# FFN gates made token by token in pairs, and the centre tap of the convolution on ScalarE

## What was changed

- Gates are made for two tiles at once with h2 as the stationary operand, tokens on partitions, 24 products of 256 columns for a pair; ScalarE copies them out of PSUM (`gate_tokens`) and TensorE turns each back (`turn_gates`). The copy and sum of the two halves (`gate_rest`, `gate_sum`) are gone.
- TensorE's order for a pair p is now gate pair, `down(2p-2)`, turns, `down(2p-1)`, `a(2p+2)`, `a(2p+3)`. The `a` tiles have four banks and the gates two of their own, six in all; x1 turned is copied to SBUF to free its banks. There are 8 slots for split FFN tiles instead of 7.
- The centre tap with the bias is an activation on ScalarE (`middle`), ahead of the other eight.
- The order of the splits on all three engines follows, with the share by `by_pool`.
- In the norm ahead of the FFN, the diagonal is made by ScalarE, and intermediates are held in PSUM. Some orders at head 0 and at the merge move.

```diff
 N_EDGE = 2 * NROW + 2
 WS = 4
-FS = 7
+FS = 8
...
-STEPS = {0: {}, 1: {("k", 0): ("turn -1",), ("k", 2): ("outer -1",), ("q", 0): ("out0 -1", "out1 -1", "norm -1")},
+STEPS = {0: {}, 1: {("k", 1): ("turn -1",), ("q", 0): ("outer -1",), ("o", 0): ("out0 -1", "out1 -1", "norm -1")},
          2: {("k", 0): ("turn_h -2",), **EVEN}}
...
-            add(("d", f - 1), entries=0)
-    add(("d", FT - 1), entries=0)
+    def add_gates(p):
+        for q in range(2):
+            tile["g", 2 * p + q], entry["g", 2 * p + q] = len(last) + q, add.entries
+        last.extend([add.entries] * 2)
+        add.entries += 1
+    for f in range(3):
+        add(("a", f))
+    add_gates(0)
+    add(("a", 3))
+    for p in range(1, FT // 2):
+        add_gates(p)
+        for f in range(2 * p - 2, 2 * p):
+            add(("d", f), entries=0)
+        if p + 1 < FT // 2:
+            for f in range(2 * p + 2, 2 * p + 4):
+                add(("a", f))
+    for f in range(FT - 2, FT):
+        add(("d", f), entries=0)
...
     if n >= TILE["a", 0]:
-        if n <= TILE["a", 2]:
-            return n in (TILE["a", 0], TILE["g", 0])
-        return n == TILE["d", FT - 1] or (n - TILE["a", 0]) % 3 != 2
+        if n < TILE["d", 0]:
+            return n not in (TILE["a", 1], TILE["g", 0], TILE["g", 3])
+        return n == TILE["d", FT - 1] or (n - TILE["a", 0]) % 3 != 1
     if TILE["v", 0] <= n < TILE["mgm", 3]:
-        return True
+        return n != TILE["v", 0] + 1
     return n == TILE["c", 0] or n > TILE["b", 0] and n % 2 == 0
...
                              start=True, stop=True)
                 ins.then_inc(row5_full, 1)
-            def turn_x1():
-
-                for j in range(KT):
-                    if j == KT // 2:
-                        pe.wait_ge(r2_taken, 1)
-                    ins = nc.tensor.transpose(ps[:, B_S + j // 4, (j % 4) * P:(j % 4 + 1) * P],
+            def turn_x1(half):
+
+                need(pe, x1_kept, half)
+                for j in range(4 * half, 4 * half + 4):
+                    ins = nc.tensor.transpose(ps[:, 3, (j % 4) * P:(j % 4 + 1) * P],
                                               x1[:, j, GRID:GRID + OWN], ident[:, :])
                 ins.then_inc(x1_turned, 1)
             gate_row()
             pe.wait_ge(diag_ready, 1)
             mm(ps[:, B_G, 0:WIN], ones[:, :], diag[:, :, :], start=True, stop=True).then_inc(r2_spread, 1)
-            turn_x1()
+            turn_x1(0)
             def down(f):
                 n = TILE["d", f]
                 weights(n)
-                pe.wait_ge(*drained(ENTRY["g", f]))
+                pe.wait_ge(hidden_freed, f + 1)
                 if f == 0:
                     pe.wait_ge(row5_ready, 1)
                 for half in range(2):
                 if f < FT - 1:
...
+            def hidden_tiles(*fs, ready=None):
+
+                for f in fs:
+                    weights(TILE["a", f])
+                    need(pe, hidden_freed, f - 3)
+                    if f == 3:
+                        pe.wait_ge(x1_kept, 2)
                 for k in range(KT):
                     if ready:
                         pe.wait_ge(ready, k + 1)
-                    for part, _, f in parts:
-                        ins = part(f, k)
+                    for f in fs:
+                        ins = products(hidden(f)[:, 0:WIN], (tile(TILE["a", f], k), (h2_hi[:, k, :], h2_lo[:, k, :])),
+                                       k == 0, k == KT - 1)
                         if k == KT - 1:
                             ins.then_inc(full, 1)
-
-            ffn_tiles([(hidden_part, "a", 0), (hidden_part, "a", 1), (gate_part, "g", 0)], h2_lo_ready)
-            for f in range(1, FT):
-                if f + 1 < FT:
-                    ffn_tiles([(hidden_part, "a", f + 1)])
-                ffn_tiles([(gate_part, "g", f)])
-                down(f - 1)
+            def gate_pair(p):
+
+                n = TILE["g", 2 * p]
+                weights(n)
+                weights(n + 1)
+                need(pe, u_ready, 2 * p - 2)
+                at = (n - TILE["a", 0]) % FS
+                own = slice(GRID, GRID + OWN)
+                for k in range(KT):
+                    two = [f[:, at:at + 2, k, :] for f in (f_hi, f_lo)]
+                    ins = products(gates_bank(p)[:, 0:2 * OWN], ((h2_hi[:, k, own], h2_lo[:, k, own]), two), k == 0, k == KT - 1)
+                ins.then_inc(full, 1)
+
+            def turn_gates(p):
+
+                pe.wait_ge(g_tok_ready, p + 1)
+                for q in range(2):
+                    ins = nc.tensor.transpose(turned_gate(2 * p + q), g_tok[:, q * OWN:(q + 1) * OWN], ident[:, :])
+                ins.then_inc(g_turned, 1)
+
+
+            hidden_tiles(0, 1, 2, ready=h2_lo_ready)
+            turn_x1(1)
+            gate_pair(0)
+            hidden_tiles(3)
+            turn_gates(0)
+            for p in range(1, FT // 2):
+                gate_pair(p)
+                down(2 * p - 2)
+                turn_gates(p)
+                down(2 * p - 1)
+                if p + 1 < FT // 2:
+                    hidden_tiles(2 * p + 2)
+                    hidden_tiles(2 * p + 3)
+            down(FT - 2)
             down(FT - 1)
...
+                if j == 0:
+                    weigh_tile(SUMS - 1)
...
-            hi_split(TILE["g", 0])
+            hi_split(TILE["a", 2])
+            act.wait_ge(r2_ready, 1)
+            for b in range(NB):
+                ins = nc.scalar.mul(diag[:, b, :], ident[:, :], mean2[:, 1, b:b + 1])
+            ins.then_inc(diag_ready, 1)
             for k in range(KT):
                 act.wait_ge(h2_ready, k + 1)
                 nc.scalar.copy(h2_hi[:, k, :], h2[:, k % 2, :]).then_inc(h2_hi_ready, 1)
+                if k == 2:
+                    act.wait_ge(x1_turned, 1)
+                    nc.scalar.copy(x1_tok[:, halves[0]], ps[:, 3, :]).then_inc(x1_kept, 1)
                 if k in SPLIT_BESIDE:
                     hi_split(TILE[SPLIT_BESIDE[k]])
...
+            def middle(f):
+
+                act.wait_ge(full, ENTRY["a", f] + 1)
+                need(act, conv_done, f - 1)
+                fn(cv_a[:, f % 2, :], hidden(f)[:, GRID:GRID + OWN], ACT.Identity, scale=par[:, FFW + 4 * FT + f:FFW + 4 * FT + f + 1],
+                   bias=par[:, FFB + f:FFB + f + 1]).then_inc(mid_ready, 1)
+
+            def gelu(f):
+                act.wait_ge(conv_done, f + 1)
+                need(act, u_ready, f - 1)
+                fn(gl[:, f % 2, :], cv[:, f % 2, :], ACT.Gelu_apprx_tanh).then_inc(gelu_ready, 1)
...
+            def gate_tokens(p):
+
+                act.wait_ge(full, ENTRY["g", 2 * p] + 1)
+                need(act, g_turned, p)
+                nc.scalar.copy(g_tok[:, :], gates_bank(p)[:, 0:2 * OWN]).then_inc(g_tok_ready, 1)
+
+
+            middle(0)
+            act.wait_ge(x1_turned, 2)
+            nc.scalar.copy(x1_tok[:, halves[1]], ps[:, 3, :]).then_inc(x1_kept, 1)
+            act.wait_ge(row5_full, 1)
+            nc.scalar.copy(gate5row[:, :], ps[:, B_T:B_T + 2, :].rearrange("p b n -> p (b n)")).then_inc(row5_ready, 1)
+            for n in range(TILE["a", 3] + 1, TILE["d", 0]):
+                hi_split(n)
+            middle(1)
+            gate_tokens(0)
+            n = TILE["d", 0]
+            gelu(0)
             for f in range(FT):
-                gate_rest(f)
-                if f + 3 < FT:
-                    hi_split(TILE["a", f + 3])
-                elif f + 2 == FT:
-                    hi_split(TILE["d", f + 1])
-                if f == 0:
-                    gelu(0)
                 u_round(f)
+                hi_split(n)
                 if f + 2 < FT:
-                    hi_split(TILE["g", f + 2])
-                    hi_split(TILE["d", f + 1])
+                    middle(f + 2)
+                hi_split(n + 1)
+                if f % 2 == 0 and f + 2 < FT:
+                    gate_tokens(f // 2 + 1)
+                hi_split(n + 2)
+                n += 3
                 if f + 1 < FT:
                     gelu(f + 1)
...
-                    weighted_values(0)
...
+                    if g == 0:
+                        weighted_values(0)
...
+                if j == KT - 1:
+                    lo_split(TILE["a", 1])
...
-            dve.wait_ge(r2_ready, 1)
-            vec.tensor_tensor(diag[:, :, :], ident[:, :].unsqueeze(1).broadcast_to([P, NB, P]),
-                              mean2[:, 1, :].unsqueeze(2).broadcast_to([P, NB, P]), ALU.mult).then_inc(diag_ready, 1)
-            lo_split(TILE["a", 1])
...
+            spread = ps[:, B_G, 0:WIN]
             dve.wait_ge(r2_spread, 1)
-            vec.tensor_tensor(r2[:, :], ps[:, B_G, 0:WIN], wmask[:, :], ALU.mult).then_inc(r2_taken, 1)
-            dve.wait_ge(r2_taken, 1)
+            chain.step(vec.tensor_tensor(spread, spread, wmask[:, :], ALU.mult))
             for k in range(KT):
                 need(dve, h2_ready, k - 1)
```

(153 more changed lines are left out.)

## What the kernel has to compute

```python
def _conv_ffn(h, w_up, conv_w, conv_b, w_down, rows):
    u = h @ w_up
    a, g = u[..., :FF_HIDDEN], u[..., FF_HIDDEN:]      # FF_HIDDEN = 2816, D_MODEL = 1024
    ...
    a = _conv2d_3x3(a, conv_w, conv_b, rows)
    return (jax.nn.gelu(a, approximate=True) * g) @ w_down

x = x + mod_x[:, 2] * y_x                              # from the token mixer
hx = _modulate(x, norm2_g[l], mod_x[:, 3], mod_x[:, 4])
x = x + mod_x[:, 5] * _conv_ffn(hx, w_up[l], ff_conv_w[l], ff_conv_b[l], w_down[l], rows)
return _rmsnorm(x, final_g)
```

## Where the time went without the edit

| what | value |
|---|---|
| time, median of 3 runs | 794.07 us (792.69 to 795.61) |
| the profiled execution's own time | 794.27 us |
| its span on the slowest core (core 1) | 792.7 us |
| spans of the 8 cores | 783.9 to 792.7 us |
| 664 to 780 us (FFN): TensorE, VectorE, ScalarE, GpSimd busy | 115.89, 110.34, 70.34, 93.25 of 116.00 us |
| cast of one FFN weight tile on ScalarE, mean | 1,053 ns |
| split of one FFN weight tile on VectorE, mean from 660 to 780 us; on GpSimd, mean | 2,194 to 2,232 ns; 2,433 ns |
| gate product on VectorE (L1707), its rounding on ScalarE (L1168), its low half on VectorE (L1668), means | 296, 267, 292 ns |

### Its profile

How to read it: one execution, slowest core, us unless ns; L and a number is a source line. 1 busy time by engine, 2 the same in 40 slices (tenths; PEclk the granted TensorE clock), 3 DMA queues, 4 the chain that set the end, 5 groups by cost and what they waited for, 6 DMA issues and landing times.

```text
span 792.7 us, 17119 instructions; the slowest of 8 cores (783.9 to 792.7 us)
## 1 busy us (share of the span) xinstructions
PE 732.6 (92%) x5434; PEld 694.6 (88%) x5434; DVE 525.9 (66%) x1044; ACT 425.3 (54%) x903; POOL 364.4 (46%) x363
## 2 busy tenths in 40 slices
PE   4788999998996999999999999998997969999995
PEld 3687999998985989989999989988997859999994
DVE  3577887420378676457754685458467688999996
ACT  5577653443544466546474565637435335666653
POOL 1025356555046255045323335046255457878873
PEclk9778999999998999999999999999999979999999
DMA  8976344645233764352345444231564446888850
GB/s 258 310 241 204 114 161 160 214 159 190 81 107 32 51 206 115 107 134 80 94 146 74 115 137 130 85 129 56 184 178 170 150 171 199 275 274 264 264 189 27
DMA packets 37783, 123.60 MB, mean 156 GB/s; under 512 B 4476, under 2 KB 8752, under 8 KB 37696
## 3 DMA queue, kind: packets, MB, share of 16 engines
q1 hardware_dynamic: 37088, 120.83, 50.5%
q0 software_dynamic: 544, 1.65, 0.9%
q10 hardware_dynamic: 64, 0.03, 0.0%
HBM read 121.94 MB, written 0.56 MB: 155 GB/s over the span
## 4 chain that ended last, share of the span: by engine, by line
PE 57%; DVE 17%; issue 11%; DMA 6%; ACT 4%; POOL 3%; DVEq 1%; SPq 0%; ACTq 0%; POOLq 0%
PE ps L556 15%; PE ps L558 15%; PE ps L557 15%; DMA w_raw<-in_wts 6%; PE ps L731 4%; DVE f_lo L1217 3%; DVE cv_a L1680 2%; POOL w_lo L1761 2%; ACT w_hi L912 1%; PE ps L626 1%; DVE cv_b L1680 1%; PE ps L742 1%; PE ps L715 1%; PE ps L721 1%; DVE w_lo L1217 1%
## 5 line engine op out<-in xcount | busy, mean ns | idle before, releaser
L1761 POOL TENSOR_TENSOR w_lo<-w_raw,w_hi 128x256 fp32r<-128x256 f32 x252 | 223.1, 917 | 287.0 <-ACT w_hi L912 287.0
L556 PE MATMUL ps<-h_hi,w_hi 128*128 128x256 f32 (+2 forms) x640 | 201.9, 316 | 4.5 <-POOL w_lo L1761 3.8
L557 PE MATMUL ps<-h_lo,w_hi 128*128 128x256 f32 (+2 forms) x640 | 197.1, 308 | 0.0
L558 PE MATMUL ps<-h_hi,w_lo 128*128 128x256 f32 (+2 forms) x640 | 197.0, 308 | 0.0
L912 ACT CAST w_hi<-w_raw 128x1024 fp32r<-128x1024 f32 x110 | 114.3, 1046 | 41.1 <-DMA w_raw<-in_wts 26.0
L556 PEld LDWEIGHTS ps<-h_hi,w_hi 128*128 128x128 f32 x640 | 122.9, 192 | 11.2 <-issue 5.6
L557 PEld LDWEIGHTS ps<-h_lo,w_hi 128*128 128x128 f32 x640 | 123.0, 192 | 5.5
L558 PEld LDWEIGHTS ps<-h_hi,w_lo 128*128 128x128 f32 x640 | 122.8, 192 | 5.7
L1217 DVE TENSOR_TENSOR w_lo<-w_raw,w_hi 128x1024 fp32r<-128x1024 f32 x47 | 61.5, 1310 | 42.1 <-ACT w_hi L912 41.4
L919 ACT ACTIVATE w_raw<-w_raw,cs 128x128 f32<-128x128 f32 x256 | 78.3, 393 | 3.6 <-DMA w_raw<-in_wts 3.6
L556 PE MATMUL ps<-w_hi,h_hi 128*128 128x256 f32 x240 | 67.8, 283 | 0.0
(11 more groups left out here) (291 smaller groups left out, 1799.8 us busy)
## 6 DMA issues: line engine op xcount, KB each, us to landing
w_raw<-in_wts SPq DMA_DIRECT2D x179, 512.0 KB, 4.7
f_raw<-in_wts SPq DMA_DIRECT2D x32, 512.0 KB, 4.9
x_in<-in_x SPq DMA_DIRECT2D x4, 512.0 KB, 7.0
x_in<-in_x SPq DMA_DIRECT2D x1, 2048.0 KB, 11.0
m_bc<-m_rows SPq DMA_DIRECT2D x16, 128.0 KB, 9.8
a_bc<-a_rows SPq DMA_DIRECT2D x16, 128.0 KB, 12.7
x_in<-in_ctx SPq DMA_DIRECT2D x1, 1024.0 KB, 7.1
x_win<-in_x POOLq DMA_DIRECT2D x1, 1024.0 KB, 11.2
```

The source lines that it names most:

```text
L556: mm(dst, s_hi, m_hi, start=first, stop=False)
L557: mm(dst, s_hi, m_lo, start=False, stop=False)
L558: return mm(dst, s_lo, m_hi, start=False, stop=last)
L1761: ins = gp.tensor_tensor(slots(n)[1][:, part], gates_raw(n)[:, part], slots(n)[0][:, part].bitcast(F32), ALU.subtract)
```

## Expected

The prediction took a wait chain through ScalarE and VectorE in each gate pair, not TensorE's work alone, to bound the FFN: 794 + 20 (pairs) + 4 (end) - 4 (diagonal) - 2 (head 0) = 812 us, 8 in 10 between 798 and 830.

## Measured

The kernel now needs 4.0% more time.

| | before | after |
|---|---|---|
| time, median | 793.38 us (792.36 to 795.61) | 825.79 us (821.27 to 828.84) |
| ratio, 95% interval | | 1.0404, 1.0380 to 1.0428 |
| span of the profiled core | 792.7 us (core 1) | 823.5 us (core 7) |
| mean of the 8 cores: start to the sums of the FFN's norm | 629.4 | 634.9 |
| from there to the first gelu | 27.0 | 23.9 |

Some executions take some per cent longer than the others of the same kernel, at a lower clock on one die or both; the times and ratios in this document are of the others only. The four stretches are read from one profiled execution each; they add up to 788.0 and 818.5 us, the means of the cores' spans. 26.6 of the 30.5 us lie between the first and the last gelu, 5.5 ahead of the FFN, and the norm gives 3.0 back.

A forecast was written before the change was run, and what follows sets the result against it.

The forecast's parts named there:

- The price of a pair: FFN loop: a wait chain of 4.2 to 4.5 us makes a gate pair take 13.95 us against 11.9.
- a risk on the slow side: FFN: gaps in each pair may bring back the granted clock of 0.68 seen where TensorE had gaps; not in the sum.
- the loop: FFN, ten gate pairs at 13.95 us against 11.9 each: plus 20 us.
- The head: Moves in the order of work at head 0: may give 1 or 2 us, counted as minus 2.
- The norm and the gate products: Diagonal in the FFN's norm moved to ScalarE: minus 4 us; a gate pair costs TensorE 2.73 us against 3.54.
- The end: End of the FFN pipeline: products of the last two gates come after both convolutions, adding about 4 us.
- What TensorE saved: FFN: by TensorE alone a gate pair takes about 11.4 us against 11.9.
- The strongest rival of the forecast: FFN: ScalarE and VectorE run far enough ahead that the chain costs TensorE nothing; about 784 us; any faster result 0.11.

## Looking back

### Why the change is slower, and where the prediction was right and wrong

**Main cause, shown.** The FFN got an order in which TensorE waits for itself. On ScalarE the copy of a gate pair, which waits for TensorE's gate products, stands ahead of the cast of a weight tile; VectorE splits that tile and only then multiplies the gate of the pair before; TensorE's next down products wait for that. The chain took 4.18 us from the end of the gate products, TensorE had 1.8 us of work in that time, and it stood for 2.41 us in nearly every pair. With the cast put ahead of the copy, the stop was 0.60 us and the kernel took 801.72 us; with the copy put behind the rounding of the product, it took 792.17 us, against 825.79 for the change and 793.2 for the kernel before. From 645 to 823 us these stops added up to 27.0 us with the change and 8.6 and 2.7 in the two others. The gates by tokens, the turns, the six banks and the tap on ScalarE were the same in all three.

The Trainium skill, page "PSUM — Partial Sum Buffer", section "Engine vs sequencer instructions", says that ScalarE's and VectorE's queues are "strict FIFO". The trace agrees: ScalarE stood for 4.04 us at the copy with a cast, a gelu and a rounding behind it.

**The price of a pair: right.** Forecast was a chain of 4.2 to 4.5 us and a period of 13.95 us against 11.9. The chain was 4.18, and the periods at full clock were 13.8 to 14.4 us, against 12.0 in the kernel before.

**The size: short, since the clock was left out of the sum.** The forecast was 812 us, with the clock told as a risk on the slow side. On the profiled core the down products behind the stop began at 687.43, 701.83, 717.26, 731.39, 745.21, 759.34, 774.77, 790.05 and 805.47 us: periods of 14.4, 15.4, 14.1, 13.8, 14.1, 15.4, 15.3 and 15.4. In the long ones products of 256 columns start 0.21 us apart for a while (704.35, 704.56, 704.78), in the others 0.11 us: the lower of the two levels, 1.2 GHz, for some 3 us behind a stop. That is about 1.3 us more in half of the pairs, an estimate of 6 us over ten. The granted clock of the stretch was 0.94, 1.00 in the kernel before and 0.99 with the copy put behind the rounding. So the loop was mis-sized, at plus 20 us where first to last gelu took 26.6.

**The head: wrong sign.** The moves at head 0 were forecast to give 1 or 2 us, with no row behind it; made alone they cost 6.1 us, 4.0 to 8.2 (798.20 beside 793.22, ratio 1.0077). One of them does it: the turn, outer product, outputs and norm of head 0 come one or two items later, the last two behind the o tile of head 1. There they stand behind a weight load that ScalarE waits for (13.1 us on the profiled core), and TensorE stops for 11.8 to 17.2 us where it stopped for 7.6. Alone, that move cost 7.2 us (800.94 beside 793.85, ratio 1.0091), and the o tile came no later than before; the other moves without it gave 4.8 us (789.51 beside 793.85, ratio 0.9940) and cut the stop to 4.9 us. The 5.5 us by which the norm of the FFN began later is one execution against one: in those of the moves alone, of the copy put behind the rounding and of the cast put ahead of the copy it began 1.7, 3.0 and 3.5 us later.

**The norm and the gate products: right.** Making the diagonal on ScalarE was to give 4 us: the wait fell from 4.41 to 0.23 us, and the stretch from the norm to the first gelu is 3.0 us shorter. That the diagonal does it is read from the wait; no run changed it alone. A gate pair was to cost 2.73 us in place of 3.54, and did. The Trainium skill, page "TensorE: Matmul & The Clock Gate", section "LDWEIGHTS (loading the stationary operand)", gives columns / 1.2 ns for a load of the stationary operand, by which an estimate for 128 columns is 107 ns. The trace agrees: in the gate tile before, eight pairs of a product of 256 columns and one of 128 took 1.77 us, 0.221 a pair, and a product of 256 columns takes 0.114 us, which leaves 0.107 for the short one, nearly as much as for the long one.

**The end: too large.** That the products of the last two gates come after both convolutions was to add 4 us. From the last gelu to the end the change took 1.4 us more than before, and 0.1 more with the copy put behind the rounding.

**What TensorE saved did not become time even without the stops.** By TensorE alone a pair would cost 11.4 us, and first to last gelu fall by about 5 us; with the copy put behind the rounding it fell by 1.9 us. GpSimd was busy for 109 of 116 us there, two splits for each f at 2.9 us each, and TensorE's largest wait was for it (3.9 us), so the new limit is probably that engine. This is read from its busy time and TensorE's waits; no run gave GpSimd less work. That kernel still has the moves at head 0, which cost 6.1 us by themselves; an estimate without them is 786 us, and no run had both.

**Sum.** Forecast: pairs +20, end +4, norm -4, head -2: +18. Measured, mean of the cores: first to last gelu +26.6, end +1.4, norm -3.0, ahead of the FFN +5.5: +30.5. The 12.5 us between the two are 6.6 of the loop, 7.5 of the head and 1.0 of the norm, less 2.6 of the end. The strongest rival of the forecast, that the engines run far enough ahead for the chain to cost nothing, is out: however far ahead ScalarE is, it waits for the gate pair at the copy.

### What to carry to other kernels

When a long product is made in one piece for two steps, find where its consumer stands in each engine's list, and follow what stands behind it: if TensorE's next need is behind it, put the consumer after that need. Price such a loop by the chain from the end of the product to the next need, less what TensorE has to do meanwhile, and add what the clock takes behind each stop. Once a stop is gone, look at which engine is busy all the time before counting on the saved products.

### What the runs showed of the hardware

- With the change TensorE stood for 2.4 us once in about 14 us, and it ran at the lower level for some 3 us behind four of eight such stops (granted clock 0.94 from 664 to 780 us). With the cast put ahead of the copy the stops were some 0.6 us and the clock was 1.00; with the copy put behind the rounding it was 0.99.
- When VectorE and GpSimd split tiles at the same time (tensor_tensor with both operands in SBUF), the one that began first kept its time in these rows. Before, GpSimd's split began at 703.60 and took 2.39 us, and VectorE's, begun at 704.96, took 2.11 us where one alone took 1.21:

```profile
704.96 2.11 DVE L1217 TENSOR_TENSOR f_lo<-f_raw,f_hi 128x1024 fp32r<-128x1024 f32 x1
```

  In the kernel after, VectorE's began first and GpSimd's took 1 us longer:

```profile
719.94 1.29 DVE L1278 TENSOR_TENSOR f_lo<-f_raw,f_hi 128x1024 fp32r<-128x1024 f32 x1 [0.60 <-ACT f_hi L954]
720.11 3.41 POOL L1819 TENSOR_TENSOR f_lo<-f_raw,f_hi 128x1024 fp32r<-128x1024 f32 x1
```

  Taking work from VectorE thus may be what made GpSimd's mean split longer: 2.43 us before, 2.62 after, 2.91 with the copy put behind the rounding. No run tested it alone.
